# A decoder layer on eight cores: the norm gain loaded as 16 rows of 128 and spread over the partitions by TensorE

### What does this kernel compute?

```python
def rms_norm(x, g):
    xf = x.astype(jnp.float32)
    y = xf * lax.rsqrt(jnp.mean(xf * xf, axis=-1, keepdims=True) + EPS)
    return (y * g.astype(jnp.float32)).astype(x.dtype)

h = rms_norm(x, norm_gain[l])          # x: 2 x 4096 x 2048 float32, norm_gain: 2048
proj = h @ w_in[l]                     # 2048 x 14928
# proj is split for a gated MLP, an indexed sparse attention and a memory attention,
y_a = gmlp_branch(...) @ w_branch_a[l]
y_b = dsa_branch(...) @ w_branch_b[l]
y_m = memory_branch(...) @ w_branch_m[l]
merged = sigmoid(g_a) * y_a + sigmoid(g_b) * y_b + sigmoid(g_m) * y_m
x = x + merged @ w_out[l]
```

### What does the change do?

The host passes the gain as 16 rows of 128 numbers (8 KB) in place of the 1 MB array. VectorE splits it into three bfloat16 pieces whose sum is the float32 number. TensorE takes, for each of the 16 rows, a column of the identity that has its one in that row, repeated 128 times, as weights, and multiplies it with the three pieces: 48 matmuls that add up in PSUM banks 4 to 7. ScalarE copies the four banks to the `gain` tile. This stands ahead of the first tile on the three engines. VectorE's first `dve_xs` waits for the last copy.

```diff
-        self.gbc_d = di("gbc", [128, D])
+        self.g16_d = di("g16", [16, 128])
...
+        self.g16 = m.tile("g16", [128], F32)
+        self.g16r = [m.tile(f"g16r{i}", [128], F32) for i in range(2)]
+        self.g16b = [m.tile(f"g16b{i}", [128], BF16) for i in range(3)]
...
     def pe_kv(self, e):
         e.wait_ge(*self.DVE.at("const", "all"))
+        self.pe_gain(e)
         self.pe_tr(e, 0)
...
         e.dma_start(out=self.posi, in_=self.pos_d).then_inc(self.POS.mark("all"), 16)
-        e.dma_start(out=self.gain, in_=self.gbc_d).then_inc(self.GAIN.mark("k"), 16)
+        e.dma_start(out=self.g16[0:16, :], in_=self.g16_d).then_inc(self.GAIN.mark("k"), 16)
+        for b in range(4):
+            e.wait_ge(*self.PE.at("gain", b))
+            e.activation(out=self.gain[:, b * 512:(b + 1) * 512], in_=self.bank(self.banks.of(("gain", b))), func=AF.Copy).then_inc(self.ACT.mark("gain", b), 1)
         e.wait_ge(*self.CONST.at("all"))
...
         if t == 0:
-            e.wait_ge(*self.GAIN.at("k"))
+            e.wait_ge(*self.ACT.at("gain", 3))
...
+    def dve_gain(self, e):
+
+        e.wait_ge(*self.GAIN.at("k"))
+        rest = self.g16[0:16, :]
+        for j in range(3):
+            piece = self.g16b[j][0:16, :]
+            e.tensor_copy(out=piece, in_=rest).then_inc(self.DVE.mark("gpiece", j), 1)
+            if j < 2:
+                e.wait_ge(*self.DVE.at("gpiece", j))
+                e.tensor_tensor(out=self.g16r[j][0:16, :], in0=rest, in1=piece, op=ALU.subtract).then_inc(self.DVE.mark("grest", j), 1)
+                e.wait_ge(*self.DVE.at("grest", j))
+                rest = self.g16r[j][0:16, :]
+
+    def pe_gain(self, e):
+
+        e.wait_ge(*self.DVE.at("gpiece", 2))
+        for b in range(4):
+            bank, before = self.banks.take(("gain", b), (self.ACT, "gain", b), 4 + b)
+            for c in range(4):
+                pick = self.ident[0:16, 4 * b + c:4 * b + c + 1].to_broadcast([16, 128])
+                for j in range(3):
+                    m = e.matmul(self.bank(bank)[:, c * 128:(c + 1) * 128], lhsT=pick, rhs=self.g16b[j][0:16, :], start=(c == 0 and j == 0), stop=(c == 3 and j == 2), skip_group_check=True)
+            m.then_inc(self.PE.mark("gain", b), 1)
+
     def dve_kv(self, e):
+        self.dve_gain(e)
         self.dve_xs(e, 0)
...
-        "gbc": rep(norm_gain[0], D), "gmembc": rep(mem_norm_gain[0], D), "cols": cols,
+        "g16": f(norm_gain[0]).reshape(16, 128), "gmembc": rep(mem_norm_gain[0], D), "cols": cols,
```

### What does the profiler show before the change?

The page is one execution under the profiler, slowest core; times in us unless marked ns, Lnnn a source line. Parts: engine busy times, 40 slices in busy tenths (PEclk is TensorE's granted clock), DMA queues, the critical chain, the costliest instruction groups (busy, mean ns, idle before and its releaser), DMA issues.

```text
span 1751.2 us, 30652 instructions; the slowest of 8 cores (1731.0 to 1751.2 us)
## 1 busy us (share of the span) xinstructions
PE 1645.7 (94%) x9918; PEld 838.7 (48%) x10080; DVE 884.9 (51%) x1397; ACT 896.8 (51%) x1539; POOL 390.3 (22%) x526
## 2 busy tenths in 40 slices
PE   2999999898899999999999999999999999999999
PEld 1777744444443434444546554444444444444444
DVE  3788733258869495799999702234412111121121
ACT  3788633576687887878889764745210100101000
POOL 0244474411200022100100110025432221222100
PEclk9999999999899999999999999999999999999999
DMA  9655976679833233244130096335564356484572
GB/s 178 222 196 192 235 103 112 108 86 156 120 50 49 37 49 49 43 76 67 31 59 8 10 180 101 49 61 96 97 95 80 66 82 111 73 157 96 117 190 78
DMA packets 181608, 173.66 MB, mean 99 GB/s; under 512 B 24272, under 2 KB 166864, under 8 KB 176848
## 3 DMA queue, kind: packets, MB, share of 16 engines
q0 software_dynamic: 130416, 94.87, 38.7%
q1 hardware_dynamic: 46144, 67.36, 13.1%
q10 hardware_dynamic: 4896, 9.46, 1.5%
HBM read 248.17 MB, written 18.35 MB: 152 GB/s over the span
## 4 chain that ended last, share of the span: by engine, by line
PE 78%; DVE 8%; DMA 4%; ACT 4%; issue 4%; POOL 1%; DVEq 0%; ACTq 0%; POOLq 0%; SPq 0%
PE ps L375 45%; PE ps L1074 13%; DVE junkb L1245 4%; PE ps L1159 4%; PE ps L1285 3%; PE ps L1271 3%; PE ps L1269 3%; PE ps L1177 2%; DVE xs L608 2%; DMA wkv<-w_in 1%; PE ps L462 1%; DMA zr<-gate_rows 1%; DMA km_rows<-zr 1%; PE ps L1069 1%; ACT relu L1192 1%
## 5 line engine op out<-in xcount | busy, mean ns | idle before, releaser
L1245 DVE TENSOR_SCALAR_CACHE_REDUCE junkb<-S,bis 128x512 uint8<-128x512 f32 (+7 forms) x160 | 417.2, 2608 | 0.4 <-issue 0.4
L375 PE MATMUL ps<-hT,wl 128*128 128x512 bf16 x1510 | 343.7, 380 | 5.4 <-DVE accm L1879 3.9
L1192 ACT ACTIVATE relu<-ps 128x1024 bf16<-128x1024 f32 x288 | 279.1, 1021 | 81.3 <-PE ps L1159 80.9
L1074 PE MATMUL ps<-hT,wf 128*128 128x512 bf16 x1229 | 293.6, 383 | 14.4 <-issue 6.1
L375 PEld LDWEIGHTS ps<-hT,wl 128*128 128x128 bf16 x1536 | 150.2, 98 | 185.8 <-issue 6.9
L1852 ACT ACTIVATE sg<-ps 128x512 f32<-128x512 f32 x64 | 38.2, 597 | 333.3 <-PE ps L375 324.1
L1074 PEld LDWEIGHTS ps<-hT,wf 128*128 128x128 bf16 x1280 | 115.2, 98 | 159.4 <-issue 43.1
L1879 DVE TENSOR_TENSOR sg<-ps,sg 128x512 f32<-128x512 f32 x64 | 44.3, 692 | 287.0 <-PE ps L375 264.4
L1303 ACT ACTIVATE P<-ps 128x512 bf16<-128x512 f32 x288 | 163.7, 602 | 17.6 <-PE ps L1285 6.2
L1285 PEld LDWEIGHTS ps<-Vt,P 128*128 128x128 bf16 x1152 | 89.5, 100 | 66.5 <-issue 9.2
L375 PE MATMUL ps<-wq,hT 128*128 128x512 bf16 x498 | 113.7, 379 | 0.7
(11 more groups left out here) (209 smaller groups left out, 2012.5 us busy)
## 6 DMA issues: line engine op xcount, KB each, us to landing
x<-xall SPq DMA_DIRECT2D x32, 1024.0 KB, 5.1
wl<-w_in POOLq DMA_DIRECT2D x14, 2048.0 KB, 18.6
wf<-w_in POOLq DMA_DIRECT2D x24, 1024.0 KB, 9.7
wq<-w_in POOLq DMA_DIRECT2D x4, 2048.0 KB, 24.8
wf<-w_mkv POOLq DMA_DIRECT2D x8, 1024.0 KB, 17.3
wl<-w_out POOLq DMA_DIRECT2D x4, 2048.0 KB, 18.5
xo<-xown SPq DMA_DIRECT2D x32, 256.0 KB, 6.9
y<-ot ACTq DMA_DIRECT2D x32, 256.0 KB, 3.1
```

What stands on the lines that cost most here:

```text
L375: i = e.matmul(self.bank(b)[:, 0:n], lhsT=lhs(k), rhs=rhs(k), start=(k == 0), stop=(k == kc - 1))
L1074: i = e.matmul(b, lhsT=w[:, k, wc:wc + 128], rhs=self.hT[:, k, hs], start=(k == 0), stop=(k == 15))
L1192: e.activation(out=self.relu_of(i, n), in_=self.psum[:, b0:b0 + 2, :], func=AF.Relu).then_inc(self.ACT.mark("relu", i, n), 1)
L1245: e.tensor_scalar(out=self.junkb[:, 0:nk], in0=Sv, scalar1=mid, scalar2=0.5 - TOPK, op0=ALU.is_ge, op1=ALU.add, accum_out=cnt).then_inc(DV ...
```

### How fast was the old version?

| what | value |
|---|---|
| median of 3 runs, us | 1746.14 (1745.31 to 1793.19) |
| profiled execution, us | 1752.76; span 1751.2 on the slowest core, 1731.0 on the fastest |
| TensorE busy | 1645.7 us, 94% |
| VectorE, ScalarE, GpSimd busy | 884.9, 896.8, 390.3 us |
| TensorE busy in 0 to 20 us of the span | 0 us |
| DMA share in 6 to 10, 10 to 16, 16 to 20, 20 to 24, 24 to 28 us | 0.99, 1.02, 1.22, 1.53, 1.21 |
| rate in 10 to 16 us | 249 GB/s |
| granted TensorE clock in 10 to 45 us / 45 to 60 us | 1.00 / 0.89 |
| VectorE's trigonometry for the rotation tables | 25.5 to 33.4 us |

### What did the forecast say?

The first 40 us were taken as bound by weight loads on full DMA engines, the added work as hidden. 1746.1 - 3.5 = 1742.6 us; predicted 1742.8 us, 8 times in 10 between 1738 and 1747.5 us.

### What happened to the run time?

About level: a run takes 0.2% less time than it did.

The changed kernel takes 1742.92 us, median of 17 runs, against 1746.29 us of the kernel before, also 17 runs: a ratio of 0.998 with a 95% interval of 0.9972 to 0.9988. That is 3.4 us less, and the interval is 2.1 to 4.9 us (0.0012 and 0.0028 of 1746). In the profiled executions the mean span of the eight cores fell from 1739.7 to 1734.8 us.

The account below looks back on a forecast made before the run.

Parts of the forecast that it names:

- The gain load is not waited for, it takes room: First 40 us: the 1 MB gain load, landing before ScalarE needs it, delays weights on full DMA engines by 3.5 us.
- the other estimate: First 40 us: the 1 MB gain load priced at that stretch's 249 GB/s, 4.2 us instead of 3.5 us.
- The shift reaches the end: Stages after the first 40 us: chained by data without fixed date, so the 3.5 us should reach the end.
- The spread is hidden: Before the first tile: building the gain on chip from 8 KB, ending near 17 us, adds nothing to the path.
- the first tile is late by 1 us at most: ScalarE's start on tile 0: squares began at 17.3 us, table load now comes early, so at most 1 us delay.
- The reason given for the hiding: First tile's projection: it waited for weights until 28 us, so a delay of at most 1 us is hidden.
- The rival of the prediction: First 40 us: small weight packets hold loads, nothing is given back, late spread adds 2 us: 1748 us; no separate chance.

### Why was the prediction right?

The prediction was 1742.8 us, within 1738 to 1747.5, from a gain of 3.5 us; measured were 1742.92 us and a gain of 3.4 us. The main cause of the gain is shown: 1 MB less stood in front of the weights of the first stage. The first value projection, which waits for the last of them, started at 34.0 us in place of 37.9 (mean of eight cores). The last of the weights landed at 33.5 us in place of 37.8. With the megabyte put back beside the spread the projection started at 37.2 us, and the gain in time was gone by the central value (ratio 1.0001, interval 0.9971 to 1.0031). With the same megabyte issued at 68 us it started at 34.1 us and the kernel took 1743.78 us, ratio 0.9974. Between these last two, run in the same rounds, the mean span of the eight cores differs by 4.8 us (medians 1739.7 and 1734.9), so where the load stands is what costs.

**The gain load is not waited for, it takes room.** This held. In the kernel before nothing waits for the gain as such: it landed near 14 us, and ScalarE began at 16 us, when the last small constant had come. A list of waits would have shown the load as free. The price was read from its share of the engines instead, 5.9% of 60 us, or 3.5 us. Without the load the index piece landed 3.8 us earlier, the keys 3.9 and the values 4.2 (means of eight cores), and the value projection started 4.0 us earlier. With the load put back beside the spread they landed 2.8 to 3.3 us later than in the changed kernel. So the 3.5 us lies between the two readings; the other estimate, 4.2 us for 1 MB at 249 GB/s, fits the first and not the second, and the runs do not choose between them. The keys and index weights, said to land together at 28.19 us, landed apart, at 23.8 and 28.1 us on the slowest core; it is the index piece that holds up tile 2. The Trainium skill, in "DMA: Bandwidth & Descriptors", section "Issuing engines are not separate DMA queues", has it that loads started by different engines run on the same 16 DMA engines and interleave. The trace agrees: a load on ScalarE's queue delayed weights on GpSimd's queue by 3 to 4 us.

**The shift reaches the end.** This held. It was 5.1 us at the last copy of index keys, 4.3 us at the first relu of the indexer and 4.8 us at the last matmul of the output projection, means over the cores of one execution each. The 17 runs of each kernel give 3.4 us for the slowest core, with 2.1 to 4.9 as the interval. The profiled pair shows more partly because the profiled execution of the kernel before was a long one: its mean span over the cores was 1739.7 us, where 27 other runs have a median of 1737.6; for the changed kernel it was 1734.8 against 1733.8 in 16 runs. The medians differ by 3.8 us, in rounds that were not the same.

**The spread is hidden.** It held in the sum, with its sizes: the 8 KB came at 9.0 us (about 9 forecast), the five VectorE operations took 1.6 us from start to end (1 forecast), the 48 matmuls 5.27 us (5.6 forecast), the last copy ended at 16.9 us (17 forecast). The picture behind "the first tile is late by 1 us at most" was incomplete, though. The constants, which had held ScalarE until 16 us, came earlier too without the megabyte. With neither load nor spread the first squares started at 11.9 us, so the spread does cost 4.1 us on ScalarE, and it only looks free against the old start of 16.2. The reason given for the hiding was that the first key projection waits for weights until 28 us. That no longer held: the index weights landed at 23.1 us, and this projection started at 25.5, with neither load nor spread at 23.1 (means of eight cores). So 2.3 us of the spread still showed there, and they were waited away one step on, at the value weights, which landed at 33.5 and 33.6 us: 0.2 us was left at the value projection. In time the kernel with neither load nor spread had a ratio of 0.997 to the kernel before (0.9954 to 0.9987), the changed kernel 0.998; the times do not tell them apart.

**How the chain of waits is to be read here.** In the kernel after it runs through the spread, which the prediction did not expect. Chain of the kernel after, 0 to 110 us (start us, us, what):

```profile
1.51 7.52 DMA g<-g
10.88 5.29 PE ps L677 x48
16.74 2.00 ACT xs L513 x2
19.56 1.90 DVE xs L615
22.09 1.90 DVE xs L615
...
31.23 0.97 DVE trig L602
33.70 1.99 ACT xs L513 x2
```

It names spread, two first tiles, rotation tables and the squares of tile 2, each behind the other almost without a gap. That is a true chain, and yet taking the spread out of it gave next to nothing in this stage: with neither load nor spread the squares of tile 2 only moved from 33.0 to 32.5 us, since then they waited for their load, and tile 3 and the value projection stand on the weights. Two paths end within half a microsecond of each other, and a chain shows only the later one. In the kernel before, tile 2 landed 3.25 us after ScalarE was done with the tables, so there the chain showed the loads and none of this work.

**The rival of the prediction** was that small packets of the weights, and not bytes, hold the loads, so that nothing is given back: 1748 us. It is refuted by the landings, which moved by about what the bytes are worth: the megabyte put back was only 144 packets beside the 6192 of the weights' queue in 60 us, and the values landed 3.3 us later for it.

### What carries over to other kernels?

A load that nobody waits for can still set a start: where the DMA engines are full, take its share of the engines, and ask which awaited load it stands beside. Here 1 MB was worth 3 to 4 us ahead of the first weights, and issued at 68 us it delayed no step up to 220 us. Moving such a load behind the awaited ones, where it can be moved, gave a ratio of 0.9974 to the kernel before, and removing it 0.998, so it does about as much. Before the preparatory work that replaces the load is made faster, look at the second path: here a head start of 4 us for the first tile was waited away at the weights.

### What did the runs show of the hardware?

In the profiled execution of the kernel with the load put back beside the spread, two cores of one die had a granted clock of 0.84 from 90 to 240 us, while TensorE was busy 149 of the 150 us; a third, on the other die, had 1.00 and was busy 145 us, and so had the first die's other two cores (1.00, 145 us). The windows view (stretch and its length, busy us of the engines, clock, DMA share, GB/s), first for one of the two cores, then for the other die's:

```profile
90.00:240.00 150.00, 149.27 (x1241) 113.87 (x1240) 105.87 (x222) 101.29 (x239) 61.99 (x122) 0.84 0.70 178
```

```profile
90.00:240.00 150.00, 145.11 (x1300) 106.63 (x1298) 107.93 (x221) 104.40 (x243) 78.68 (x149) 1.00 0.74 189
```

On the two cores the stretch from the first to the last copy of index keys took 154.8 us, on the other six 142.3 us. The loss of 12.5 us is over three times what the change brings, which is why the landings and starts of the first 50 us, ahead of that stretch, were read in that execution and not its total. What lowered the clock is not shown.
